# A hybrid mLSTM/HGRN2 encoder block in fp32: low gate weights stacked beside the high ones, sums moved from TensorE to VectorE, rows spread by DMA, two pairs of down slots

## Chip, cores and metric

The kernel runs on the eight cores of one Trainium2 chip. Each core computes 128 of the 1024 tokens, with no exchange between cores. The metric is the device time of the slowest core in microseconds: 865.88 us before the change (median of 3 runs, 865.74 to 867.11).

## What is computed

The reference is one layer in fp32, width D = 1024, 1024 tokens:

```python
z = rmsnorm(x, norm_mix_g)
proj = z @ w_in            # ml q,k,v,o, 16 gate columns, hg q, forget fwd and bwd, i, g, two merge gates
qk = silu(dwconv(ml_qk))   # width 3
h = mlstm(q, k, v, gates) forwards + backwards        # 4 heads of 256, states C and n, den = sum(scores) + w * (q . n)
y_m = head_rmsnorm(h) * sigmoid(ml_o)
o = hgrn2(q, 1 - f, v, log f) forwards + backwards    # 8 heads of 128
y_h = head_rmsnorm(o) * silu(hg_g)
x = x + (sigmoid(g_m) * (y_m @ w_bm) + sigmoid(g_h) * (y_h @ w_bh)) @ w_out
x = x + cross_attention(rmsnorm(x), rmsnorm(mem))     # 4 heads, 256 memory tokens
x = x + (gelu(dwconv(u @ w_up_a)) * (u @ w_up_g)) @ w_down,  u = rmsnorm(x)       # 2816 wide
return rmsnorm(x)
```

In mLSTM h_t = num / max(|den|, exp(-m_t)).

## The kernel before, in words

**Order.** The work is a hand-written list of steps, `STEPS` (L65 to L85). Every engine walks through the same list; a step's name and indices select what each engine does for it (`step` of TensorE, ScalarE and VectorE). TensorE counts `pe_done` at the end of a step. Step n writes PSUM pair `PAIR[n]`, in general n % 4 (two banks of 512 fp32); TensorE waits until the former user of the pair is evacuated (`free`). So an engine that is late holds TensorE up four steps later, or where a step waits for a semaphore of its own. Filler steps are put between dependent ones by their place in the list.

**Stage 1** (to `STAGE1`) works on all 1024 tokens, since every core needs the states that reach its own 128. Weights come in panels of 1024 x 256 fp32 (1 MB) by SyncE's queue into a ring `raw`. A product that needs the full precision of fp32 at the higher rate of fp32r is made of three: weights and tokens are split into a high and a low part (`split`: ScalarE copies the high part, VectorE subtracts for the low part; for tokens `zhi`, and `low(k)` for `zlo`), and hi.hi, hi.lo and lo.hi are added in PSUM. The step `gate` (L602) makes the 16 gate columns, in four groups of 4 within a 128-column tile (32 apart, `BWD`), for all tokens, six products of 512 columns for each of eight depth tiles k; in between it makes parts of the first value tile, `value_parts`, as filler. `WARM` (L56, L895) products of ones run ahead of it. VectorE adds eight squares (`add_squares`), a product with ones in the step `ssq` (L625) sums them over the partitions, ScalarE and VectorE make 1/rms of it (`norms`, L1489), which scales the gate rows `grow`. From these VectorE and ScalarE make the mLSTM weights `wcol`, decays, and three rows for each head and direction over the window (`rowr`, L1411): log weights, state weights and exp(-m). `rcol` (L631) turns 1/rms into columns. `Ktr` transposes the convolved keys, VectorE multiplies them with the weights (`kwn`), and `Kst` makes the states in a bank that VectorE has cleared (`clear`, L1639). This repeats for four heads, with HGRN2 (`In`, `Dtr`, `HGst`) in between.

**Stage 2** works on the own window of 130 tokens in plain fp32, where a matmul is two records in the trace. HGRN2 is a tree of seven levels (`hL`), mLSTM needs its rows on all partitions: the steps `mb` (L747) spread them with a selection matrix `sel` by 24 products, which VectorE adds to E or multiplies with q (`qw`), and ScalarE copies (`em`). `mSA` makes the scores; `mN` (L761), for each head j and direction, two tiles of the numerator and one of the denominator, three products each: `ones` with E, and two with the state sum n broadcast to 128 columns. VectorE divides (L1821). `hXA`, `hXB`, `hT` and `hx` are products of one or few columns for the window's ends. `msq` (L774), `hsq` and `ssm` (L780) sum squares with ones; `MG`, `BM`, `BH`, `OUT` are the merge.

**Cross attention and FFN.** The keys and values of the memory (`KX`, `VX`) use two slots of split halves (`whx`, `wlx`); a half is split when the one two before it is used (`half_before` L145, `FREED_BY`, `_LATER` L174). `n2` and `n3` (L817) sum the squares of x2; VectorE's `rms_tail` (L1440) makes 1/rms and, in the step KX(0,1) (L1885), u by eight products. The FFN is eleven rounds of `UA`, `UG` (up) and `DN` (down, L858), accumulated in one pair. The slots of `DN` are the same two; the last `DN` adds x2 by eight products with the identity ahead of its own (L861).

GpSimd multiplies the level products of the tree, and starts DMAs: the halo rows, `xw`, `xm` and `gfin`.

## Time and profile before

| | us |
|---|---|
| median of 3 runs | 865.88 |
| profiled execution | 864.07 |
| its span, slowest core | 862.3 |
| spans of the eight cores | 860.1 to 862.3 |
| TensorE busy | 843.4 (98%) |
| VectorE, ScalarE, GpSimd busy | 411.2, 288.7, 16.4 |
| DMA | 119.38 MB, mean 138 GB/s |

The span is that of core 4, from the first to the last instruction. A busy TensorE is not one at its peak: matmuls are pipelined, so the time from start to start counts, not the mean length. A granted clock of 1.00 in a stretch is 2.4 GHz, 0.50 is 1.2 GHz.

### The profile page before, as it was taken

The numbers are of one execution on the slowest core, as the hardware profiler recorded it, in microseconds if no ns is written. First come the engines' busy times: TensorE is split into PE (matmuls) and PEld (weight loads), VectorE is DVE, ScalarE is ACT, GpSimd is POOL, SyncE is SP. The second block draws the span as 40 slices with busy tenths as digits, with TensorE's granted clock in tenths as the row PEclk, the third lists the DMA queues.
The fourth block names the chain that finished last, engine by engine and source line by source line (L and its number), as shares of the span: only waits on it lengthen the run. The fifth ranks groups of instructions, "written<-read, shape, count | busy, mean of one in ns | idle before, by whom it ended". The sixth has DMA issues, their size and how long they took to land.

```text
span 862.3 us, 15086 instructions; the slowest of 8 cores (860.1 to 862.3 us)
## 1 busy us (share of the span) xinstructions
PE 843.4 (98%) x6348; PEld 801.8 (93%) x6348; DVE 411.2 (48%) x710; ACT 288.7 (33%) x475; POOL 16.4 (2%) x37
## 2 busy tenths in 40 slices
PE   5999999999999999999999999999999999999996
PEld 5888999989999899998999999999999998999995
DVE  4779751174411744117431777562525322465664
ACT  5672442235322153221522341051304333322333
POOL 0000000000000000000003000000000000000000
PEclk9999999999999999999999999899999999999998
DMA  8600321002210022100215865129897582999980
GB/s 249 191 35 0 107 90 50 1 2 93 104 50 1 1 99 98 50 1 1 106 42 166 271 216 190 50 81 288 252 291 245 188 245 58 311 341 340 336 276 25
DMA packets 19904, 119.38 MB, mean 138 GB/s; under 512 B 3674, under 2 KB 4314, under 8 KB 6398
## 3 DMA queue, kind: packets, MB, share of 16 engines
q1 hardware_dynamic: 18456, 115.76, 40.9%
q0 software_dynamic: 944, 2.13, 0.8%
q8 instruction: 51, 0.84, 0.4%
q10 hardware_dynamic: 438, 0.53, 0.2%
q14 instruction: 15, 0.12, 0.1%
HBM read 117.87 MB, written 0.52 MB: 137 GB/s over the span
## 4 chain that ended last, share of the span: by engine, by line
PE 90%; DVE 5%; ACT 2%; issue 2%; DMA 0%; DVEq 0%; ACTq 0%; POOL 0%
PE ps L498 84%; PE ps L591 4%; PE ps L596 2%; DVE wlo L1371 0%; ACT whi L922 0%; DMA hT<-in_key_mask 0%; DVE wlx L1371 0%; DVE kcv L1562 0%; DVE kcv L1564 0%; DVE grow L1497 0%; ACT grow L999 0%; ACT whx L922 0%; DVE kwn L1671 0%; DVE kpre L1544 0%; DVE gtmp L1397 0%
## 5 line engine op out<-in xcount | busy, mean ns | idle before, releaser
L498 PE MATMUL ps<-whi,zhi 128*128 128x256 f32 (+1 forms) x608 | 174.0, 286 | 0.0
L498 PE MATMUL ps<-wlo,zhi 128*128 128x256 f32 (+1 forms) x608 | 172.0, 283 | 0.0
L498 PE MATMUL ps<-whi,zlo 128*128 128x256 f32 (+1 forms) x608 | 172.0, 283 | 0.0
L498 PEld LDWEIGHTS ps<-wlo,zhi 128*128 128x128 f32 x608 | 116.6, 192 | 0.6 <-issue 0.2
L498 PEld LDWEIGHTS ps<-whi,zhi 128*128 128x128 f32 x608 | 116.6, 192 | 0.7 <-issue 0.2
L498 PEld LDWEIGHTS ps<-whi,zlo 128*128 128x128 f32 x608 | 116.6, 192 | 0.0
L1371 DVE TENSOR_TENSOR wlo<-raw,whi 128x1024 fp32r<-128x1024 f32 x40 | 48.6, 1224 | 137.0 <-ACT whi L922 136.8
L498 PE MATMUL ps<-zw,raw 128*128 128x130 f32 (+1 forms) x864 | 100.1, 275 | 0.0
L498 PEld LDWEIGHTS ps<-zw,raw 128*128 128x128 f32 x864 | 98.5, 191 | 0.3
L498 PE MATMUL ps<-zhi,whi 128*128 128x512 f32 x208 | 80.3, 392 | 0.0
L498 PE MATMUL ps<-zhi,wlo 128*128 128x512 f32 x208 | 79.7, 390 | 0.0
L498 PE MATMUL ps<-zlo,whi 128*128 128x512 f32 x208 | 79.7, 389 | 0.0
L498 PE MATMUL ps<-u,raw 128*128 128x128 f32 (+1 forms) x608 | 69.9, 274 | 0.0
L498 PEld LDWEIGHTS ps<-u,raw 128*128 128x128 f32 x608 | 69.2, 191 | 0.3
L922 ACT ACTIVATE whi<-raw 128x1024 fp32r<-128x1024 f32 x40 | 42.0, 1058 | 66.8 <-PE ps L498 63.7
L965 ACT ACTIVATE nat<-ps,rcol 128x256 f32<-128x256 f32 x56 | 22.2, 476 | 75.1 <-PE ps L498 74.7
L498 PEld LDWEIGHTS ps<-zhi,wlo 128*128 128x128 f32 x208 | 39.0, 188 | 8.3
L498 PEld LDWEIGHTS ps<-zlo,whi 128*128 128x128 f32 x208 | 39.1, 188 | 7.9
L498 PEld LDWEIGHTS ps<-zhi,whi 128*128 128x128 f32 x208 | 38.6, 188 | 7.3
L591 PE MATMUL ps<-nat,kwn 128*128 128x257 f32 (+1 forms) x224 | 38.4, 328 | 0.6 <-DVE ps L1642 0.6
L591 PEld LDWEIGHTS ps<-nat,kwn 128*128 128x128 f32 x224 | 33.7, 191 | 4.0 <-issue 1.1
L1371 DVE TENSOR_TENSOR wlx<-rawd,whx 128x1024 fp32r<-128x1024 f32 x22 | 26.8, 1225 | 7.7 <-ACT whx L922 7.7
(373 smaller groups left out, 1290.3 us busy)
## 6 DMA issues: line engine op xcount, KB each, us to landing
raw<-in_w_UG SPq DMA_DIRECT2D x11, 1024.0 KB, 10.4
rawd<-in_w_DN SPq DMA_DIRECT2D x11, 1024.0 KB, 9.0
raw<-in_w_MG SPq DMA_DIRECT2D x6, 1024.0 KB, 5.9
raw_late<-in_w_UA SPq DMA_DIRECT2D x6, 1024.0 KB, 10.5
raw<-in_w_UA SPq DMA_DIRECT2D x5, 1024.0 KB, 10.5
xall<-in_x_all SPq DMA_DIRECT2D x8, 512.5 KB, 12.4
raw<-in_w_K SPq DMA_DIRECT2D x4, 1024.0 KB, 4.7
raw<-in_w_B SPq DMA_DIRECT2D x4, 1024.0 KB, 7.6
```

The lines of the kernel that those rows point to most:

```text
L498: return pe.matmul(o, l, r, start=start, stop=stop)
L591: ins = pe.matmul(o, key(i), value(i), start=i == 0, stop=i == CHUNKS - 1, skip_group_check=True)
L596: return pe.transpose(o, i, ident[0:k, 0:k])
L922: A_(half_part(whi, w, j, h), half_raw(w, j, h), ACT.Copy).then_inc(hi_done, 1)
L965: line.free(A_(nat[:, c, 0:HD] if c < CHUNKS else (vA, iA)[v][:, heads], src, ACT.Copy, scale=rcol[:, c:c + 1]))
L1371: TT(half_part(wlo, w, j, h), half_raw(w, j, h), half_part(whi, w, j, h), ALU.subtract).then_inc(lo_done, 1)
```

## The change

- The low parts of the gate weights go into columns 4 to 7 of each group of 32, beside the high ones. Two products (with zhi and with zlo) take the place of three, for 16 instead of 24 pairs of them. ScalarE copies 40 rows; GpSimd moves rows 4 to 39 by DMA to rows 0 to 35 of another tile and adds them. The k=0 part of a value tile moves from `ssq` to `gate`. `WARM` is 4. VectorE's order of low parts and square adds is another.
- `rcol` uses eight transposes of one row. The clear for the first `Kst` stands ahead of VectorE's kwn product.
- `mb` is no step any more. GpSimd writes the rows to DRAM after `window_rows` and reads them back, repeated for each partition, into E, qw and em. What VectorE and ScalarE do with them is bound to the steps O(1), O(2) and hL(6).
- Denominators: VectorE makes `den_terms`, by two multiply-adds for each head and direction; TensorE sums them with one product instead of three. For the squares of mLSTM, of the memory and of x2, VectorE adds tiles ahead, and TensorE makes 4, 1 and 2 products instead of 8.
- HG(2) moves ahead of hT, MG(0) ahead of msq, n2 behind KX(0,1), u to KX(1,0), the square of the memory to MG(4).
- Odd `DN` have slots of their own, `whd` and `wld`, in the place of Kx and Vx; splits of `DN` move from UG to UA; x2 times identity moves into n3.

```diff
-WARM = 14
+WARM = 4
...
-          ("mc",), ("O", 1), ("mb", 0, 0), ("hL", 3), ("O", 2), ("mb", 0, 1), ("hL", 4), ("O", 3), ("mb", 2, 0), ("mb", 2, 1), ("hL", 5),
-          ("HG", 0), ("hL", 6), ("mb", 1, 0), ("mb", 1, 1), ("mSA",), ("HG", 1), ("hXA",), ("hXB",), ("hT",), ("hx",), ("mN", 0), ("mN", 1),
-          ("HG", 2), ("mN", 2), ("mN", 3), ("ho", 0), ("ho", 1), ("HG", 3), ("msq",), ("hsq", 0), ("hsq", 1)]
-STEPS += [("MG", j) for j in range(8)]
+          ("mc",), ("O", 1), ("hL", 3), ("O", 2), ("hL", 4), ("O", 3), ("hL", 5), ("HG", 0), ("hL", 6), ("mSA",), ("HG", 1), ("hXA",), ("hXB",), ("HG", 2), ("hT",), ("hx",), ("mN", 0), ("mN", 1),
+          ("mN", 2), ("mN", 3), ("ho", 0), ("ho", 1), ("HG", 3), ("MG", 0), ("msq",), ("hsq", 0), ("hsq", 1)]
+STEPS += [("MG", j) for j in range(1, 8)]
 STEPS += [("BM", 0), ("BM", 1), ("ssm",), ("BM", 2), ("BM", 3)] + [("BH", j) for j in range(4)] + [("OUT", j) for j in range(4)]
-STEPS += [("KX", 0, 0), ("n2",)] + [("KX", j, c) for j in range(4) for c in range(2) if j + c] + [("VX", 0), ("VX", 1)]
+STEPS += [("KX", 0, 0), ("KX", 0, 1), ("n2",)] + [("KX", j, c) for j in range(1, 4) for c in range(2)] + [("VX", 0), ("VX", 1)]
 STEPS += [("QX", j) for j in range(4)] + [("xsA",), ("VX", 2), ("xsB",), ("xtA",), ("VX", 3), ("xtB",), ("xa", 0), ("xa", 1)]
 STEPS += [("OX", j) for j in range(4)] + [("n3",)]
...
+ROW_WORK = {("O", 1): [(0, 0)], ("O", 2): [(0, 1)], ("hL", 6): [(1, 0), (1, 1)]}
...
+    if w == "DN" and j:
+        return ("DN", j - 2, h) if j > 1 else None
...
-_LATER = {("KX", 0): ("OUT", 2), ("VX", 2): ("QX", 2), **{("DN", i): ("UG", i) for i in range(DOWN)}}
+_LATER = {("KX", 0): ("OUT", 2), ("VX", 2): ("QX", 2), **{("DN", i): ("UA", i) for i in range(DOWN)}}
...
-                    pe.wait_ge(gate_hi, 1)
-                    hi, lo = half_part(whi, "gate", 0, 0), half_part(wlo, "gate", 0, 0)
+                    both = half_part(whi, "gate", 0, 0)
                     o = [two(n, HALF)[:, b] for b in range(2)]
                     t = [slice(b * HALF, (b + 1) * HALF) for b in range(2)]
                     for k in range(KT):
-                        if k == 2:
-                            pe.wait_ge(hi_done, 1)
+                        pe.wait_ge(*((gate_lo, k + 1) if k < 2 else (lo_done, 1)))
                         pe.wait_ge(z_hi, k + 1)
                         for b in range(2):
-                            mm(o[b], hi[:, k], zhi[:, k, t[b]], k == 0, False)
+                            mm(o[b], both[:, k], zhi[:, k, t[b]], k == 0, False)
                         pe.wait_ge(z_lo, k + 1)
                         for b in range(2):
-                            mm(o[b], hi[:, k], zlo[:, k, t[b]], False, False)
-                        pe.wait_ge(*((gate_lo, 1) if k < 2 else (lo_done, 1)))
-                        for b in range(2):
-                            ins = mm(o[b], lo[:, k], zhi[:, k, t[b]], False, k == KT - 1)
+                            ins = mm(o[b], both[:, k], zlo[:, k, t[b]], False, k == KT - 1)
+                        if k == 1:
+                            pe.wait_ge(lo_done, HALF_NO[("V", 0, 0)] + 1)
+                            value_parts(AT[("Vn", 0, 1)], "V", 0, 1, 0, (0,))
                         if 0 < k < KT - 1:
                             h, r = (k - 1) // 4, (k - 1) % 4
                             pe.wait_ge(lo_done, HALF_NO[("V", 0, h)] + 1)
                             value_parts(AT[("Vn", 0, 0)], "V", 0, 0, h, (r,))
                     return ins
                 if kind == "ssq":
-                    value_parts(AT[("Vn", 0, 1)], "V", 0, 1, 0, range(KT // 2)).then_inc(mid_step, 1)
+                    value_parts(AT[("Vn", 0, 1)], "V", 0, 1, 0, range(1, KT // 2)).then_inc(mid_step, 1)
                     pe.wait_ge(sq_used, KT)
                     for t in range(2):
...
-                        ins = mm(pair_of(n)[:, c:c + 1], rs[:, c * P:(c + 1) * P], ident[:, 0:1], True, True)
+                        ins = tr(pair_of(n)[:, c:c + 1], rs[0:1, c * P:(c + 1) * P])
...
-                        for i in range(3):
+                        for i in range(2):
                             o = two(n, 3 * WIN)[:, d, i * WIN:(i + 1) * WIN]
                             v = slice(j * HD + i * P, j * HD + (i + 1) * P)
-                            mm(o, vA[:, v] if i < 2 else ones[:], E[:, d, j], True, False)
+                            mm(o, vA[:, v], E[:, d, j], True, False)
                             for k in range(2):
-                                st = Cst[:, j, d, k, i * P:(i + 1) * P] if i < 2 else Cst[:, j, d, k, HD:HD + 1].to_broadcast([P, P])
-                                ins = mm(o, st, qw[:, d, 2 * j + k], False, k == 1)
+                                mm(o, Cst[:, j, d, k, i * P:(i + 1) * P], qw[:, d, 2 * j + k], False, k == 1)
+                    pe.wait_ge(den_in, 2 * (j + 1))
+                    for d in range(2):
+                        ins = mm(two(n, 3 * WIN)[:, d, 2 * WIN:3 * WIN], ones[:], den_terms[:, d, j], True, True)
                     return ins
                 if kind == "msq":
-                    pe.wait_ge(m_sq, 1)
+                    pe.wait_ge(m_sums, 1)
                     for h in range(ML_HEADS):
-                        for k in range(2):
-                            ins = mm(two(n, 2 * WIN)[:, h // 2, h % 2 * WIN:(h % 2 + 1) * WIN], ones[:], ym[:, 2 * h + k], k == 0, k == 1)
...
-                    pe.wait_ge(mem_sq, 1)
-                    for k in range(KT):
-                        ins = mm(pair_of(n)[:, 0:M], ones[:], Kx[:, k], k == 0, k == KT - 1)
-                    return ins
+                    pe.wait_ge(mem_sums, 1)
+                    return mm(pair_of(n)[:, 0:M], ones[:], Kx[:, 0], True, True)
...
-                    for k in range(KT):
-                        if k % 2 == 0:
-                            pe.wait_ge(nsq, (1 if kind == "n2" else 5) + k // 2)
-                        ins = mm(pair_of(n)[:, 0:WIN], ones[:], nrm[:, k], k == 0, k == KT - 1)
+                    if kind == "n3":
+
+                        m = AT[("DN", 0)]
+                        pe.wait_ge(free[PAIR[m]], TURN[m])
+                        for k in range(KT):
+                            pe.wait_ge(x2_done, 5 + k // 2)
+                            mm(pair_of(m)[:, k * P:(k + 1) * P], x2[:, k, 1:1 + OWN], ident[:], k % 4 == 0, False)
+                    pe.wait_ge(n_sums, 3 if kind == "n2" else 6)
+                    for k in range(2):
...
-                    if j == DOWN - 1:
-                        for k in range(KT):
-                            mm(pair_of(n)[:, k * P:(k + 1) * P], x2[:, k, 1:1 + OWN], ident[:], False, False)
...
+            pool.wait_ge(g_rows, 2)
+            pool.dma_start(grow_low, grow_both[ML_HEADS:, :, 0:SEQ]).then_inc(g_low, 16)
+            pool.wait_ge(g_low, 16)
+            pool.tensor_tensor(grow[:, :, 0:SEQ], grow[:, :, 0:SEQ], grow_low, ALU.add).then_inc(g_sum, 1)
...
+                if j == 1:
+
+                    pool.wait_ge(w_wm, 2)
+                    for d in range(2):
+                        for i, w in enumerate((WIN, WIN + 1, WIN)):
+                            pool.dma_start(row_dram[d * ML_HEADS:(d + 1) * ML_HEADS, i, 0:w], rowr[BWD * d:BWD * d + ML_HEADS, i, 0:w]).then_inc(rows_out, 16)
...
+            spread = lambda i, w: bass.AP(row_dram.tensor, i * (WIN + 1), [[0, P], [3 * (WIN + 1), 2 * ML_HEADS], [1, w]])
...
+            pool.wait_ge(pe_done, AT[("Q", 1)] + 1)
+            pool.dma_start(E[:].rearrange("p d h t -> p (d h) t"), spread(0, WIN)).then_inc(e_in, 16)
             pool.wait_ge(pe_done, AT[("hL", 1)] + 1)
+            pool.dma_start(view(qw, 0, [2 * WIN, 2 * ML_HEADS], [1, WIN + 1]), spread(1, WIN + 1)).then_inc(qw_in, 16)
+            pool.wait_ge(pe_done, AT[("hL", 3)] + 1)
+            pool.dma_start(em[:].rearrange("p d h t -> p (d h) t"), spread(2, WIN)).then_inc(em_done, 16)
...
+            add_squares(1)
             split("V", 0, 1)
+            add_squares(2)
             low(4)
-            add_squares(1)
+            add_squares(3)
+            low(5)
+            low(6)
+            add_squares(4)
+            low(7)
             for k in range(5, KT):
-                low(k)
-            for k in range(2, KT):
                 add_squares(k)
             split("K", 0, 0)
...
+            def denominator_terms(h):
+
+                for d in range(2):
+                    line.free(STT(den_terms[:, d, h], qw[:, d, 2 * h], Cst[:, h, d, 0, HD:HD + 1], E[:, d, h], ALU.mult, ALU.add))
+                dve.wait_ge(dve_line, line.n)
+                for d in range(2):
+                    STT(den_terms[:, d, h], qw[:, d, 2 * h + 1], Cst[:, h, d, 1, HD:HD + 1], den_terms[:, d, h], ALU.mult, ALU.add).then_inc(den_in, 1)
...
+                    elif a[1]:
+                        clear(AT[("Kst", 0, 0)], HD + 1)
...
+                    for h in range(2):
+                        denominator_terms(h)
...
+                        dve.wait_ge(e_in, 16)
...
+                    line(dve.tensor_copy(eh[:, d], view(qw, d * KT * WIN + WIN, [2 * WIN, ML_HEADS])))
+                    line(TT(odd, q_odd, even, ALU.mult))
+                    line(TT(even, q_even, even, ALU.mult))
...
+                    if j == 0:
+                        for h in range(2, ML_HEADS):
+                            denominator_terms(h)
...
+                elif (kind, *a) == ("MG", 4):
+                    dve.wait_ge(mem_sq, 1)
+                    for k in (4, 2):
+                        line(TT(Kx[:, 0:k], Kx[:, 0:k], Kx[:, k:2 * k], ALU.add))
+                    TT(Kx[:, 0], Kx[:, 0], Kx[:, 1], ALU.add).then_inc(mem_sums, 1)
...
+                    for q in {2: (1,), 3: (2, 3)}.get(j, ()):
+                        dve.wait_ge(nsq, 4 * i + q + 1)
+                        TT(nrm[:, 0:2], nrm[:, 0:2], nrm[:, 2 * q:2 * q + 2], ALU.add).then_inc(n_sums, 1)
+                        dve.wait_ge(n_sums, 3 * i + q)
...
-                elif kind == "KX" and (j, a[1]) == (0, 1):
+                elif kind == "KX" and (j, a[1]) == (1, 0):
```

## Rows read from the trace of the kernel before

**Rows 1.** The page, its first part: busy time, share of the span and instructions.
```profile
PE 843.4 (98%) x6348; PEld 801.8 (93%) x6348; DVE 411.2 (48%) x710; ACT 288.7 (33%) x475; POOL 16.4 (2%) x37
```

**Rows 2.** Timeline, VectorE and TensorE: start us, us, engine line, operation [idle before <-releaser].
```profile
49.61 2.29 DVE L1497 TENSOR_TENSOR grow<-grow,rs 36x2048 f32<-36x2048 f32 x1
...
104.53 1.76 PE L591 MATMUL ps<-nat,kwn 128*128 128x257 f32 x7 [0.65 <-DVE ps L1642]
```

**Rows 3.** Timeline of TensorE in the first 41 us.
```profile
8.82 6.13 PE L498 MATMUL ps<-ones 128*128 128x128 f32 x28 [8.82 <-issue]
...
33.06 0.63 PE L498 MATMUL ps<-zhi,whi 128*128 128x512 f32 x2
...
34.45 0.28 PE L498 MATMUL ps<-whi,zhi 128*128 128x256 f32 x1
...
40.20 1.88 PE L498 MATMUL ps<-rs,ones 128*128 128x512 f32 x4
```

**Rows 4.** Timeline of ScalarE, then VectorE, between 21 and 39 us.
```profile
21.71 1.15 ACT L1035 ACTIVATE zhi<-xall,col 128x1024 fp32r x1 [1.33 <-DMA xall<-in_x_all]
...
29.40 1.28 DVE L1459 SCALAR_TENSOR_TENSOR zlo<-xall,col,zhi 128x1024 fp32r<-128x1024 f32 x1 [1.04 <-ACT zhi L1035]
30.60 7.51 DVE L1464 TENSOR_TENSOR rs<-rs,sq 128x1024 f32<-128x1024 f32 x6
```

**Rows 5.** Timeline of GpSimd, then VectorE, between 465 and 472 us.
```profile
465.21 1.89 POOL L1342 TENSOR_TENSOR tot<-F 128x1024 f32<-128x1024 f32 x1 [4.34 <-ACTq L1305]
...
467.91 1.39 DVE L1603 TENSOR_TENSOR osb<-Y 128x1024 f32<-128x1024 f32 x1 [1.58 <-ACTq L1130]
```

**Rows 6.** DMA issues: count, KB each, median us from issue to landing.
```profile
xall<-in_x_all SPq DMA_DIRECT2D x8, 512.5 KB, 12.4
...
raw<-in_w_O SPq DMA_DIRECT2D x3, 1024.0 KB, 6.5
...
xw<-in_x_win POOLq DMA_DIRECT2D x1, 528.0 KB, 5.3
...
rows<-nat POOLq DMA_DIRECT2D x14, 1.0 KB, 1.5
```

**Rows 7.** Timeline of TensorE: mb, mN and the squares of the memory.
```profile
517.82 2.05 PE L498 MATMUL ps<-rows,Xf 36*128 36x130 f32 x16
...
543.66 0.40 PE L498 MATMUL ps<-E,ones 128*128 128x130 f32 x2
...
544.35 0.39 PE L498 MATMUL ps<-E,vA 128*128 128x130 f32 x2
...
610.27 3.62 PE L498 MATMUL ps<-Kx,ones 128*128 128x256 f32 x16
```

**Rows 8.** Timeline of VectorE: the first two heads of mN, and ahead of the merge.
```profile
546.62 0.17 DVE L1827 TENSOR_TENSOR ps<-ps,mht 128x6 f32<-128x6 f32 x1 [4.81 <-issue]
...
550.94 0.17 DVE L1827 TENSOR_TENSOR ps<-ps,mht 128x6 f32<-128x6 f32 x1
...
606.89 0.43 DVE L1859 TENSOR_TENSOR mg<-ps,sg 128x260 f32<-128x260 f32 x1 [19.07 <-PE ps L498]
```

**Rows 9.** Timeline of VectorE at the weights of cross attention.
```profile
657.20 2.21 DVE L1888 SCALAR_TENSOR_TENSOR u<-x,col,rs 128x130 f32<-128x130 f32 x8
659.33 1.22 DVE L1371 TENSOR_TENSOR wlx<-raw,whx 128x1024 fp32r<-128x1024 f32 x1
```

**Rows 10.** Timeline of TensorE: n3, and the last down product.
```profile
741.32 2.00 PE L498 MATMUL ps<-nrm,ones 128*128 128x130 f32 x16
...
849.77 1.95 PE L498 MATMUL ps<-ident,x 128*128 128x128 f32 x16
852.50 0.47 PE L498 MATMUL ps<-whx,hhi 128*128 128x512 f32 x1 [0.78 <-DVE wlx L1371]
```

**Rows 11.** Stretches of 1 us: PE, PEld, DVE, ACT, POOL busy (count), then granted clock, DMA share, GB/s.
```profile
536.00:537.00 1.00, 1.00 (x10) 1.00 (x10) 0.78 (x4) 0.00 (x0) 0.00 (x0) 0.93 0.73 197
...
543.00:544.00 1.00, 1.00 (x8) 1.00 (x7) 0.00 (x0) 0.00 (x0) 0.00 (x0) 0.66 0.00 0
```

More of the change, by code:

```diff
@@ L1471, in _ @@
             dve.wait_ge(gate_hi, 1)
[L1472 removed]
+            groups = lambda t: t.rearrange("p k (g n) -> p k g n", n=BWD)
+            both = groups(half_part(whi, "gate", 0, 0))
+            first_cols, more_cols = both[:, :, :, 0:ML_HEADS], both[:, :, :, ML_HEADS:2 * ML_HEADS]
+            weights = groups(wgr)[:, :, :, 0:ML_HEADS]
+            for k in range(2):
+                TT(more_cols[:, k], weights[:, k], first_cols[:, k], ALU.subtract).then_inc(gate_lo, 1)
             low(0)
             dve.wait_ge(hi_done, 1)
[L1475 removed]
+            for k in range(2, KT):
+                ins = TT(more_cols[:, k], weights[:, k], first_cols[:, k], ALU.subtract)
+                if k < KT - 1:
+                    line.free(ins)
+            ins.then_inc(lo_done, 1)
             low(1)
@@ L1937, in step @@
                         STT(y[:, c], pair_of(n)[:, c], fin[:, 0:1], gfin[:, c], ALU.mult, ALU.mult).then_inc(y_done, 1)
+                for row, d in ROW_WORK.get((kind, *a), []):
+                    step(n, "mb", row, d)
                 for h in FREED_BY.get((kind, *a), []):
```

123 lines of the change are left out of this document (61 added, 62 removed).

## The prediction

> **What bounds the kernel now.** I read the page first. TensorE is busy for 843 of 862 us, 98% of the span, and no other engine reaches half [rows 1]; so the time is, nearly, what TensorE is given to do, and an instruction taken from it is worth its own length unless another engine becomes late. Then I read the chain of waits for the places where TensorE is not its own bound. There is one long one: from the evacuation of the mean square at 42 us the chain runs over VectorE and ScalarE (norm, gate rows at 49.61, and so on) until VectorE clears a bank and TensorE, idle for 0.65 us, starts the first mLSTM state at 104.53 [rows 2]. From there the chain is TensorE almost to the end, with short breaks at the cross-attention weights and at the last down product. So three questions decide: how much work leaves TensorE, whether the start and that early chain move with it, and whether VectorE can follow where the work goes to it. The profiled execution is 864.07 us, a span of 862.3 and 1.8 around it; the median of the runs is 865.88, 1.8 more. The sum is made on the span and taken from both alike.
>
> **Start and gate stage.** The 14 warm-up products are 28 records in 6.13 us, 0.219 each, against 0.11 for such a record later: they run at 1.2 GHz, the later ones at 2.4 [rows 3, 7]. The gate step spends six products of 512 columns on a depth tile, 1.39 us for the last one (33.06 to 34.45) [rows 3], 0.23 each. The change needs four, as the low parts sit in unused columns of the same stationary tile: 16 x 0.23 = 3.7 us less. It also takes 12 products of 256 columns (of the 48 that fill 34.45 to 40.20, 0.12 each, so 1.4 us) out of the step behind and puts them into the gate step at k=1 as filler. And ten warm-up products go, 4.4 us at their pace. TensorE could thus begin at 10.6, but it can't run ahead of its operands: zhi(4) waits for its DMA and ends at 22.9, and zlo(7) ends at 30.7 [rows 4]. In VectorE's new order two square adds (1.25 each, 7.51 for six [rows 4]) and a split stand before low(4), which ends near 24.9, then low(5) at 27.4, low(6) at 28.6, one add, low(7) at 31.1. TensorE walked through this order ends the gate step near 32.5 instead of 34.45, and the shortened step behind it at 36.8 instead of 40.20: 3.4 us. The squares are all added by 34.9, ahead of that. If the array is still at 1.2 GHz until 18 us, the filler takes twice as long, but the same operands gate k=4, so the answer stays.
>
> **The early chain.** It starts with the mean square and so moves by 3.4 us. The low rows must now be added: ScalarE copies 40 rows instead of 36 (same length), GpSimd moves them by DMA and adds 2048 columns. Its add of 1024 columns took 1.89 us [rows 5], so 3.8; the DMA lies between the 1.5 us of a 1 KB copy and the 12.4 us of a half-megabyte load in the crowded start [rows 6]; the queues at 37 us are nearly free, which is nearer to the small one, so I take 4. Ready at 37.0 + 0.5 + 4 + 3.8 = 45.3; needed at 49.61 - 3.4 = 46.2. It fits by under 1 us; the far end of the DMA would cost 7.5 us.
> While GpSimd adds, VectorE refines the norm on that same chain. With GpSimd busy VectorE's 128x1024 add took 1.39 us instead of 1.23 or so [rows 5, 4]. The Trainium skill (GPSIMD Engine Reference, the table of the engine's interfaces) says that GpSimd shares its SBUF interfaces with VectorE and names instructions with two SBUF inputs as the ones that collide. By the row, some 3.8 us of overlap cost 0.5 us; by the shorter row alone, nothing. I take 0.5. The clear now stands ahead of the 1.0 us kwn product instead of behind it, so the bank is free 1.3 us sooner; TensorE's own arrival improves by 3.4 + 0.9 (eight transposes of 1 record for eight products of 2). Both meet near 100.4 instead of 104.53: **-4.1** (bounds -5.0 and, with the late DMA, +3).
>
> **Work that leaves TensorE later.** The 24 row-spreading products (mb): 16 records take 2.05 us with the drain of the last [rows 7], so 48 cost **-6.0**. Their place is taken by six small DMAs to DRAM in stage 1 and three spreads back of some 530 KB each, issued over 20 us ahead of their readers (O1, hL6, mN0); a spread is what the xw load is, 528 KB in 5.3 us, and a panel lands 6.5 us after its issue and is read some 10 us after it [rows 6], so TensorE's panels have slack and I cost the spreads at nothing. If their short rows held up two panels by 2 us beyond that slack, +4; a gain is excluded, since they only add traffic. On VectorE the E rows need one add of 520 columns instead of two of 260, and fewer qw products: no more work.
> Denominators: of six records (0.69 us, 543.66 to 544.35 [rows 7]) two stay, 0.22; 8 x 0.46 = **-3.7**. The squares of mLSTM: 8 records of 0.11, **-0.9**. Memory squares: 16 records take 3.62 us with the drain [rows 7], 2 stay: **-3.0**; their three adds on VectorE (2.4 us) fall into the 19 us in which it idles ahead of the merge [rows 8].
> VectorE pays in the mN stretch. One head takes it 4.3 us (546.62 to 550.94), and one multiply-add of 130 columns 0.28, as the eight of u in 2.21 us [rows 8, 9]. Each head adds four of those and two hand-overs, 1.3 us. TensorE needs 3.0 us a head now; VectorE has 4 x 4.3 + 2 x 1.3 between the first head's end and the last, and the bank of the last head comes free 22.8 us after mN starts, while TensorE has mN, ho, HG(3) done at 21.1. The moved MG(0) has to wait for that bank: **+1.7** in three pieces.
>
> **Weights of cross attention.** n2 loses 12 records, 1.3 us. But VectorE's norm tail, its 2.21 us of u and then the next split are the limit already: the split at 659.33, ready at 660.55 [rows 9], is what tile KX(1,1) waited for, some 0.5 us. With n2 one tile later, u stands ahead of the split for KX(2,0), which is ready 14.2 us after OUT ends; before, that tile started at 14.0. **0**: what is taken from n2 is waited out there.
>
> **Down products.** Before the last one TensorE spends 1.8 us on x2 times identity and 0.9 waiting, because the split waits for the slot of the product ahead: 849.77 to 852.50 [rows 10]. With a second pair of slots the split is early. But it moves to UA, between conv and the gate product on VectorE, 2.4 us of it, and the four steps from the gate product to hid's low part behind it (2.0 us together) end at 850.6, after the product before the last is done (849.77): the last one starts 1.8 us earlier, not 2.7. The identity products go to n3 (from 741.32 [rows 10]) and lie in front of its adds: two adds of 0.43 behind the last square end near 743.8, so n3 ends at 744.3 instead of some 743.1, +1.15. **-0.7** together. In the steady period VectorE's shift is covered, since its next reader is 10 us off.
>
> **Clock.** After 2.4 us of one-column products the granted clock fell to 0.50 and was back within the microsecond from 543 [rows 11]; 6.7 us at half pace cost some 3.3. HG(2) now stands behind these columns, and would be at half pace in place of mN: no change, with +-1.5. The Trainium skill (TensorE: Matmul & The Clock Gate, Part 1) says that first matmuls run at 1.2 GHz and that the number is run-variable, which speaks against a shorter warm-up: by it a rival follows below.
>
> **Sum.** -4.1 - 6.0 - 3.7 - 0.9 - 3.0 + 1.7 + 0 - 0.7 = -16.7 us; profiled execution 864.1 to 847.4, median **849.2**.
>
> **Rivals.**
> *All of it counts*: VectorE keeps up and the low rows cost nothing, so the 1.7 and 0.5 fall away and n2's 1.3 comes in: 865.9 - 20.2 = 845.7. For it: VectorE is 48% busy. Against: the 4.3 us a head. 0.10.
> *A new wait in the early chain or the middle*: the GpSimd sum is late by 2 to 7.5 us, or a second dip of the clock (3.3), or panels held up (4): 852 to 857, middle 854. For it: the slack of under 1 us; against: the queues are nearly idle there. 0.25.
> *The removed products were hidden*: no change, 865.9. 98% busy with a chain of TensorE speaks against. 0.04.
> *Slower: the array stays at 1.2 GHz after the short warm-up.* With four products it meets the gate step cold, with small gaps for operands. Its records from 14.71 to 40.20 are 25.5 us at 2.4 GHz, 21.8 after the cut; at half pace from 10.6 on they end at 54 instead of 36.8: +17.6, which makes 866.8, and more with each further us; over 868 if it lasts to 58. It decides from about 54 us on. Against: in this trace the clock rose within the 6.13 us of warm-up, and the new start keeps TensorE at work most of the time. In short of that, a rise by 18 us costs nothing. 0.03.
>
> **Numbers.** The forecast with its own bounds (846.5 to 852) has 0.58, the rivals 0.10, 0.25, 0.04 and 0.03. The range, 845 to 856, takes in most of the first two rivals and leaves out less than two in ten. About 0.2% (1.7 us) can be told from no change: faster 0.93, same 0.04, slower 0.03.
>
> **What would show it.** Right: the ones products of the mean square start near 36.8; the first state near 100.4; no records of rows times selection; pieces of idle TensorE ahead of mN(2), HG(3) and MG(0); a wait of about 2 us at KX(2,0); the last down product about 0.9 us after the one before; VectorE's share up. Wrong: GpSimd's add ends after VectorE's refine; a granted clock of 0.5 behind 20 us; TensorE waiting for a panel between 480 and 530; two dips of the clock near 525.

## The result, and the profile after

The changed kernel took 872.51 us (median of 4 runs, 871.43 to 873.60) beside 865.81 for the kernel before (864.08 to 867.11): a ratio of 1.0079, 95% interval 1.0056 to 1.0101. It is slower, by little but beyond the interval. The forecast was 849.2. The profiled execution took 873.60 us.

First, how long each core took, and its mean granted clock:

```profile
core 4: 871.5 us, clock 0.958
core 5: 871.5 us, clock 0.958
core 6: 855.4 us, clock 0.984
core 7: 850.7 us, clock 0.990
```

Before, all eight cores lay within 2.2 us of each other. Now cores 0 to 5 took 867 to 872 us, cores 6 and 7 851 to 855. The first part of the page, and its clock line, are of core 5:

```profile
PE 844.4 (97%) x6178; PEld 801.1 (92%) x6178; DVE 422.7 (48%) x736; ACT 286.0 (33%) x473; POOL 28.1 (3%) x48
...
PEclk8998999999999999999999998999999999888887
```

170 records fewer than in [rows 1], and yet TensorE is busy 1 us longer. The last six digits of the clock line say where. These are stretches of core 5, then of core 7 (TensorE's busy time and count first; the last three columns are granted clock, DMA share, GB/s):

```profile
740.00:760.00 20.00, 20.00 (x150) 19.47 (x149) 12.50 (x28) 7.30 (x10) 0.00 (x0) 0.87 1.00 333
760.00:800.00 40.00, 40.00 (x268) 38.42 (x266) 21.09 (x45) 8.94 (x13) 0.00 (x0) 0.81 0.88 297
800.00:850.00 50.00, 50.00 (x319) 47.37 (x318) 25.36 (x52) 12.27 (x18) 0.00 (x0) 0.81 0.70 233
```

```profile
740.00:760.00 20.00, 20.00 (x161) 19.13 (x160) 14.43 (x29) 5.98 (x9) 0.00 (x0) 1.00 0.99 326
760.00:800.00 40.00, 40.00 (x307) 37.80 (x306) 23.45 (x49) 10.91 (x16) 0.00 (x0) 1.00 0.98 338
```

From 745.3 to 746.5 us on, soon after the FFN begins, cores 0 to 5 are granted 0.81 of the clock until their last product, and from 760 to 800 us core 5 does 268 records where core 7 does 307. This is neither of the two levels of [rows 11]. It comes by pairs of cores (0 and 1, 2 and 3, 4 and 5), at the same time within some 0.2 us in a pair. From UA(0) to the last down product core 5 needs 126.7 us (737.85 to 864.52), core 7 110.0 (734.09 to 844.12). These 16.7 us are most of the 20.8 between the two spans; 3.5 more were there at the first state (107.92 against 104.40). In every one of the four executions two or three pairs had it; in the four of the kernel before, no time shows it.

For the rest of the text, an execution is called disturbed when one or more pairs of cores show this level, and undisturbed otherwise.

The second finding is the early chain. VectorE, then GpSimd, core 5:

```profile
45.71 1.23 DVE L1459 TENSOR_TENSOR sq<-sq 128x1024 f32<-128x1024 f32 x1
46.97 5.53 DVE L1460 SCALAR_TENSOR_TENSOR rs<-sq 128x1024 f32<-128x1024 f32 x1
52.65 2.28 DVE L1538 TENSOR_TENSOR grow<-grow,rs 36x2048 f32<-36x2048 f32 x1 [0.15 <-DVE rs L1460]
```

```profile
38.22 0.85 POOL L1335 DMA_DIRECT2D Sst<-grow  x1 [33.97 <-ACT grow L1288]
46.09 5.33 POOL L1337 TENSOR_TENSOR grow<-grow,Sst 36x2048 f32<-36x2048 f32 x1 [7.03 <-DMA Sst<-grow]
```

The same on core 7, VectorE twice, then GpSimd:

```profile
44.28 1.23 DVE L1460 SCALAR_TENSOR_TENSOR rs<-sq 128x1024 f32<-128x1024 f32 x1
50.02 2.29 DVE L1538 TENSOR_TENSOR grow<-grow,rs 36x2048 f32<-36x2048 f32 x1 [4.51 <-POOL grow L1337]
44.44 5.54 POOL L1337 TENSOR_TENSOR grow<-grow,Sst 36x2048 f32<-36x2048 f32 x1 [7.08 <-DMA Sst<-grow]
```

The refine (the three operations that sharpen 1/rms) ends with one that should take 1.2 us. On core 5 it began 0.9 us after GpSimd's addition, took 5.53, and ended 1.1 us after that addition: by these times it was not slowed, it stood until GpSimd was through, and then ran. On core 7 it began just ahead of the addition, took 1.23, and the multiplication of grow then waited 4.51 us for GpSimd. So grow starts as GpSimd ends (core 7, and five others), or one refine operation later (cores 5 and 6). On core 5 that is 52.65 against the 49.61 of [rows 2].

The start differs from core to core, so the better measure is the time from the ones products of the mean square to this multiplication. It is 9.4 us on every core of the kernel before, and 13.7 to 14.6 here.

TensorE's longest waits on core 5 (us in total, times, longest), and the rows of the main ones:

```profile
PE ps L512 <- issue: 11.4, 4, 8.5
PE ps L512 <- ACTq L978: 3.7, 1, 3.7
PE ps L512 <- ACT zhi L1045: 1.2, 1, 1.2
PE ps L512 <- DVEq L1867: 0.9, 1, 0.9
PE ps L609 <- DVE ps L1691: 0.8, 1, 0.8
```

```profile
64.85 0.80 PE L512 MATMUL ps<-zhi,whi 128*128 128x512 f32 x1 [3.68 <-ACTq L978]
...
537.26 5.74 PE L512 MATMUL ps<-zw,raw 128*128 128x130 f32 x32 [0.91 <-DVEq L1867]
553.44 0.71 PE L512 MATMUL ps<-X,ones 128*128 128x130 f32 x4 [0.15 <-DVE X L1686]
566.92 3.84 PE L512 MATMUL ps<-zw,raw_late 128*128 128x130 f32 x32 [0.48 <-DVEq L1882]
655.76 0.36 PE L512 MATMUL ps<-mhi,whx 128*128 128x256 f32 x1 [1.83 <-issue]
```

The wait at 64.85 is new and costs most: ScalarE can't empty the values' bank before it has 1/rms as columns, TensorE stands for 3.7 us, and its clock falls to 0.50 within that wait, for 6.8 us. All eight cores have this wait, of 3.7 to 4.5 us. The dip at 15.6 to 22.4 us is new too, behind the short warm-up:

```profile
16.00:22.00 6.00, 5.77 (x26) 5.68 (x27) 4.09 (x5) 6.00 (x7) 0.00 (x0) 0.50 0.99 331
...
63.00:70.00 7.00, 5.15 (x12) 4.09 (x13) 6.70 (x13) 5.48 (x10) 1.04 (x2) 0.53 0.00 0
```

The DMA spreads of the rows each took far longer than the load that I had taken for their measure [rows 6], and the weight panels beside them took longer too. That load itself, xw, now took 17.3 us beside them, for 5.3 before. No product waited for any of these:

```profile
raw<-in_w_HG SPq DMA_DIRECT2D x3, 1024.0 KB, 14.7
...
xw<-in_x_win POOLq DMA_DIRECT2D x1, 528.0 KB, 17.3
qw<-window_rows POOLq DMA_DIRECT2D x1, 524.0 KB, 16.0
E<-window_rows POOLq DMA_DIRECT2D x1, 520.0 KB, 13.8
```

### The profile page after: what moved, and what is told of

Same layout as the page of the kernel before. It is cut to its first block and busy times, and to the rows that moved or that the text cites. A ratio compares the mean times of both kernels' runs of the same rounds, so it can differ in the third digit from the quotient of the medians.

```text
span 871.5 us, 14777 instructions; the slowest of 8 cores (850.7 to 871.5 us)
## 1 busy us (share of the span) xinstructions
PE 844.4 (97%) x6178; PEld 801.1 (92%) x6178; DVE 422.7 (48%) x736; ACT 286.0 (33%) x473; POOL 28.1 (3%) x48
## 5 line engine op out<-in xcount | busy, mean ns | idle before, releaser
L512 PE MATMUL ps<-zw,raw 128*128 128x130 f32 (+1 forms) x864 | 102.2, 279 | 0.9 <-DVEq L1867 0.9
L512 PEld LDWEIGHTS ps<-zw,raw 128*128 128x128 f32 x864 | 100.4, 194 | 1.4 <-DVEq L1867 1.0
L512 PE MATMUL ps<-zhi,whi 128*128 128x512 f32 x208 | 82.5, 403 | 4.8 <-ACTq L978 3.7
L512 PE MATMUL ps<-u,raw 128*128 128x128 f32 (+1 forms) x608 | 80.1, 300 | 0.0
L512 PEld LDWEIGHTS ps<-u,raw 128*128 128x128 f32 x608 | 79.4, 215 | 0.4
L512 PE MATMUL ps<-zhi,wlo 128*128 128x512 f32 x192 | 75.7, 394 | 0.0
L512 PEld LDWEIGHTS ps<-zhi,wlo 128*128 128x128 f32 x192 | 36.6, 191 | 7.9
L609 PE MATMUL ps<-nat,kwn 128*128 128x257 f32 (+1 forms) x224 | 38.4, 327 | 0.8 <-DVE ps L1691 0.8
L512 PEld LDWEIGHTS ps<-u,raw_late 128*128 128x128 f32 x224 | 29.5, 214 | 0.4
```

The costliest lines, as they stand in the source:

```text
L512: return pe.matmul(o, l, r, start=start, stop=stop)
L609: ins = pe.matmul(o, key(i), value(i), start=i == 0, stop=i == CHUNKS - 1, skip_group_check=True)
```

## The experiments

Times of each kernel are compared with those of the kernel before, beside it on the same chip. The chips differ from group to group. Differences named "undisturbed" are those of medians of the undisturbed executions; in a disturbed one the level can also last longer than the FFN, which makes it 20 to over 100 us slower. The kernel before is disturbed too, in 17 of 63 executions over all chips, and on one chip in 5 of 7. None of these 17 was traced; the mean clocks of their pairs, down to 0.812 over a whole execution, are what tells of the level. The theories with letters are those of the expectations.

### Which part brings 0.81, first four

**b_downs_only**: the kernel before, with the change's down products (slots whd and wld, splits at UA, x2 times identity in n3).

> The kernel before with the change's down products alone: odd DN in slots of their own, the splits at UA, x2 times identity in n3. Theory A (the changed down products bring the granted clock of 0.81 that stands in the profile of the changed kernel from 746 us on): from about 745 us on several cores show 0.81, in pairs, and the time is 865.8 - 0.7 + 16 to 20, so 881 to 886. Theory B (the early part brings it: idle TensorE at 64 us and the dips of the clock) and theory C (the middle brings it: row spreads, denominators, the order around n2): no 0.81 on any core, and the step's own worth, -0.7 by my sum, -1.8 if n3 costs nothing: 864 to 865.5.

864.55 against 865.01 us, ratio 0.9999 (0.9988 to 1.0009); disturbed once in ten. The down products alone are worth nothing that can be measured, -0.5 by the undisturbed medians, and don't bring the level. Theory A falls as it stood.

**c_no_downs**: the changed kernel without them.

> The changed kernel with the down products as before (one pair of slots, splits at UG, x2 times identity ahead of the last). Theory A: no core at 0.81, and the time is that of the undisturbed cores of the changed kernel, 852 to 857 (spans 851 to 856). Theories B and C: still 0.81 from about 745 us on on most cores, 871 to 875.

860.29 us, ratio 0.9954 (0.9937 to 0.9971), no core at 0.81 in four executions: theories B and C, by which the early part or the middle is enough, fall too. But it isn't the 852 to 857 of theory A. TensorE waits 2.20 us at n3, since VectorE's adds now lie ahead of it, and its clock dips to 0.50 behind that wait on six of eight cores:

```profile
733.75 1.20 PE L508 MATMUL ps<-nrm,ones 128*128 128x130 f32 x4 [2.20 <-DVE nrm L1925]
```

**d_early_only**: the kernel before, with the early part of the change.

> The kernel before with the change's early part alone (stacked gate weights, low rows added by GpSimd, 4 warm-up products, VectorE's new order, transposes in rcol, clear ahead). Every theory: grow's multiplication near 52.7 instead of 49.6 us, TensorE idle 3 to 4 us near 64, a dip of the clock there, so 0 to +3 us of its own by the first state: 866 to 869. Theory B: besides, cores at 0.81 from about 745 us on, and 880 or more. Theories A and C: none.

868.31 us, ratio 1.0043 (1.0026 to 1.0060): +3.0 us undisturbed (867.94 against 864.98). The whole early part costs, where I had -4.1. Disturbed in two of six.

**e_no_early**: the changed kernel with the early part as before.

> The changed kernel with the early part as before (three gate products, 14 warm-up products, eight one-column products in rcol, the clear behind). Theory B: no core at 0.81, one dip of the clock at the window's ends, and a time of 850 to 853, which would be the fastest so far. Theories A and C: 0.81 from about 745 us on on most cores, 868 to 872.

One undisturbed execution, 853.72 us, -11.3; the other five had 0.81, three of them on cores 2 and 3 alone (in the profiled one from 737.0 and 737.3 us on). The time is 0.7 us above the 850 to 853 of theory B. Its claim on the level failed, as the level comes without the early part; and it came on fewer cores than theories A and C had it.

### Which part of it, second four

**a_split_ug**: one word of the changed kernel.

```diff
-**{("DN", i): ("UA", i) for i in range(DOWN)}}
+**{("DN", i): ("UG", i) for i in range(DOWN)}}
```

> The changed kernel with the splits of the down weights at UG again, second slots and x2 times identity in n3 kept. The 0.81 level needs the changed down products together with the middle, by the four kernels before. Theory P (what VectorE and ScalarE do beside the up products matters): no core at 0.81, 857 to 859. Theory Q (the passage into the FFN matters: the identity products fill TensorE's wait at n3): still 0.81 on most pairs, 871 to 875.

859.5 to 860.5 us in three executions, a little above the expected 857 to 859, and 876.9 and 877.8 in two, where the kernel before beside it was disturbed in five of seven. That chip can't tell P from Q. In its profile cores 4 and 5 had 0.81 from 95.0 to 254.7 us and full clock after: the level is not bound to the FFN.

**f_downs_sums**: b_downs_only, with two products in n2 and n3.

> The kernel before with the changed down products and with the squares of x2 added on VectorE, so that n2 and n3 have two products each instead of eight. Theory Q: this gives n3 the same passage as in the changed kernel (16 identity records, 0.3 us idle, 4 ones records, UA), so 0.81 from about 745 us on: 878 to 884. Theory R (0.81 needs the shorter work ahead of the FFN, the middle): no 0.81. Of its own the reduction of the sums gives 0 to -1.5 us: 863 to 865.

**r_f_again** is the same kernel on another chip:

> f_downs_sums unedited on another chip: the kernel before with the changed down products and the short n2 and n3. Theory Q: 0.81 in at least half of the executions, much more often than in the kernel before beside it. Theories T and Z: as often as in the kernel before. Without 0.81: 864 to 866.

The first was disturbed in five of six, the kernel before beside it in five of seven. The second was disturbed in three of twelve, against two of seventeen, and gained 0 us undisturbed (ratio 1.0001, 0.9990 to 1.0012). The short n3 alone doesn't bring the level in half of the executions, as theory Q had it.

**h_ident_last**: the changed kernel, x2 times identity back ahead of the last down product.

> The changed kernel with x2 times identity back ahead of the last down product; second slots and splits at UA kept. Theory Q: TensorE waits some 2.2 us at n3 again, a dip to 0.50 there on most cores, no 0.81; 858 to 861. Theory P: 0.81 stays, 871 to 876.

859.06 us undisturbed, disturbed three times in four on the same bad chip. Theories P and Q stay undecided.

**i_dve_add**:

```diff
-            pool.wait_ge(g_low, 16)
-            pool.tensor_tensor(grow[:, :, 0:SEQ], grow[:, :, 0:SEQ], grow_low, ALU.add).then_inc(g_sum, 1)
...
-                dve.wait_ge(g_sum, 1)
+                dve.wait_ge(g_low, 16)
+                line(TT(grow[:, :, 0:SEQ], grow[:, :, 0:SEQ], grow_low, ALU.add))
```

> The changed kernel with the low gate rows added by VectorE behind its refine instead of by GpSimd beside it (the DMA stays). Theory S (GpSimd's add and VectorE's refine hold each other up): the refine's last operation takes 1.2 to 1.4 us instead of 5.53, the added 2048 columns 2.3 to 2.5, and grow's multiplication starts near 50.8 instead of 52.65 us; 1.5 to 2 us of the early chain come back, or up to 3.5 with the dip near 64 us gone on some cores. Theory S' (the DMA is what is late, landing at 46): the refine is still long or the start stays at 52 or later. The 0.81 level stays as in the changed kernel by every theory (same FFN): 868 to 873.

855.78 and 855.87 us undisturbed, -9.6 against its own kernel before; disturbed in three of five. Its VectorE (core 1):

```profile
48.06 1.22 DVE L1458 SCALAR_TENSOR_TENSOR rs<-sq 128x1024 f32<-128x1024 f32 x1
49.43 2.29 DVE L1536 TENSOR_TENSOR grow<-grow,Sst 36x2048 f32<-36x2048 f32 x1 [0.15 <-DVE rs L1458]
51.75 2.29 DVE L1537 TENSOR_TENSOR grow<-grow,rs 36x2048 f32<-36x2048 f32 x1
```

Theory S holds: 1.22 in place of 5.53, no wait for the DMA on this core, and the dip near 64 us is gone on all eight cores. The 51.75 is later than the expected 50.8, as this core's ones products came late, at 40.02. From the ones products to the multiplication of grow it takes 11.7 us on all eight cores: 2.0 to 2.8 less than in the changed kernel, and 2.3 more than in the kernel before, which is the length of the added operation.

### The changed kernel again, and three others

**j_after_again**: unedited.

> The changed kernel itself, unedited, beside the kernel before on the same chip. Theory T (0.81 is a level that any of these kernels can be given, by pairs of cores and by chance; the kernel before had it too beside the last four kernels, at 883 to 884 with one pair): some executions without it, with all cores at 850 to 856 and a time of 856 to 858, so -8 to -9 us against executions of the kernel before without it. Theory U (the changed kernel brings it on itself): at least one pair at 0.81 in nearly every execution, again 871 to 875, while the kernel before stays free of it.

Three executions took 857.63, 857.98 and 858.01, all cores at 850.7 to 855.9 and clocks of 0.984 to 0.993; three took 873 to 874, each with cores 6 and 7 at 871 to 872. Ratio of the undisturbed 0.9909 (0.9890 to 0.9929), -7.9 us. So apart from the third clock level the change makes this kernel faster, by half of what was forecast.

**l_middle_only**: the kernel before, with the middle alone.

> The kernel before with the middle alone: rows spread by DMA, denominators, sums of squares on VectorE, fillers, n2 behind KX(0,1). No early part, down products as before. My sum gives it -6.0 - 3.7 - 0.9 - 3.0 + 1.7 = -11.9; what is seen in the kernel without the early part (-11.3 in its one execution without 0.81) less the -0.5 of the down products gives -10.8; a dip to 0.50 near 735 as in the kernel without the down products takes 1.7 back. 853 to 856 against 865 in executions without 0.81. Theory T: 0.81 as often as in the kernel before beside it.

857.46 us, ratio 0.9908 (0.9893 to 0.9923): -8.4, where 853 to 856 was expected; undisturbed in all five. The 2.20 us at n3 stand there too, and a dip behind.

**m_clear_first**: e_no_early with the transposes in rcol and the clear ahead.

> The changed kernel with the gate stage, the warm-up and GpSimd's sum as before, but eight transposes in rcol and the clear ahead kept. By my sum these two are worth 0.9 and up to 1.3 us: 851.5 to 853 in executions without 0.81. If the array is bound elsewhere by then (the state waits for the clear no longer, but for the product ahead): 853 to 854.

852.95 and 854.05 us undisturbed, -12.4; disturbed in four of six.

**n_dve_warm14**: i_dve_add with

```diff
-WARM = 4
+WARM = 14
```

> The changed kernel with the low gate rows added by VectorE and with 14 warm-up products. Theory V (the short warm-up costs: half pace until 20 to 23 us on most cores makes the gate step late): the granted clock is 1.00 from about 15 us on, the ones products of the mean square start 1 to 2 us earlier (37 to 38 us), and 854 to 855. Theory W (operands gate the step anyway): 38.9 as in the changed kernel, 855.5 to 857.

854.77 us, ratio 0.9872 (0.9854 to 0.9890), -11.1; undisturbed in all four. The time and the ones products of core 1, at 37.89, are as theory V has them. But over the eight cores they start at 36.98 to 39.34, with a median of 38.4, and in the changed kernel with its four warm-up products at 36.24 to 39.81, with a median of 38.2. So the rows don't show that the longer warm-up makes the gate step earlier. **s_n_again**, the same on another chip:

> n_dve_warm14 unedited, the changed kernel with VectorE's sum and 14 warm-up products. Theories Q and Z: it has the same n3 and FFN as the control and gets 0.81 as often, so that none in four was chance. Theory T: as the kernel before. Without 0.81: 854 to 856.

854.22 to 855.36 us undisturbed, ratio 0.9875 (0.9850 to 0.9900); disturbed in two of five. The medians of all its executions, disturbed ones too, are 854.77 and 855.36 us, below the 865.8 and 872.5 of the two kernels.

### The passage into the FFN

**o_full_n3**: m_clear_first with eight ones products in n3, and **q_m_again**, m_clear_first unedited beside it.

> The changed kernel without its gate stage, warm-up and GpSimd sum (as m_clear_first), and with eight ones products in n3 again, so that the stretch from the identity products to UA is that of the kernel with the down products alone. Of its own +1.3 us against m_clear_first: 854 to 855.5 in executions without 0.81. Theory Q (the short n3 makes the 0.81 level likelier): in at most one in five executions. Theory T (any of the kernels can be given it, with a chance of the chip's and not of the kernel's): as often as in the control and in the kernel before beside it. Theory Z (a program with the middle's shorter work before a dense FFN gets it, whatever n3 is): as often as the control, more often than the kernel before.

> m_clear_first unedited, as the control on the same chip. 852.5 to 854 in executions without 0.81; theories Q and Z: 0.81 in at least half of its executions; theory T: as often as in the kernel before beside it.

The control was disturbed in seven of seven, with 869 to 871 us in five of them; o_full_n3 in three of six, 854.69 us undisturbed (ratio 0.9878, 0.9854 to 0.9903). The kernel before: two of seventeen. Theory T, that the kernel has no part in the chance, can't be held against seven of seven. Whether the longer n3 of o_full_n3 helps, three of six can't tell.

**t_new_slots_no_ident** and **u_ident_old_slots**: q_m_again with one of the two parts of the down change each.

> q_m_again with x2 times identity back ahead of the last down product; second slots and splits at UA kept. TensorE waits some 2.2 us at n3. Theory Q' (the filled wait at n3 makes the 0.81 level likely, since TensorE then enters the FFN straight out of the products of cross attention): in at most one execution in five. Theory P' (the slots and the earlier splits do it): in at least half. Without 0.81: +1.5 to +2.5 us against q_m_again's undisturbed cores, so 854.5 to 856.5.

> q_m_again with one pair of down slots and the splits at UG as before; x2 times identity kept in n3. Theory Q': the 0.81 level in at least half of its executions, one pair at 867 to 869. Theory P': in at most one in five. Without 0.81: 0.5 to 1 us more than q_m_again's undisturbed cores, as the last down product waits for its split: 853.5 to 855.

Disturbed in one of six and three of eight, on a chip where the kernel before was in six of eleven. So neither half made the level likelier there than in the kernel before. The whole, q_m_again, was not run on that chip, so this is no test of Q' against P'. Undisturbed 855.1 us (-9.9; 0.9892, 0.9875 to 0.9909) and 856.4 (-8.6; 0.9903, 0.9885 to 0.9920), the second 1.4 above what was expected. With old slots and the identity products gone from ahead of the last down product, nothing covers its split any more:

```profile
842.99 0.47 PE L506 MATMUL ps<-whx,hhi 128*128 128x512 f32 x1 [2.56 <-DVE wlx L1389]
```

## Why the prediction was wrong, point by point

**The clock step failed: it had no third level.** That makes the sign: 872.5 against 858.0 without it, 14.5 us, and 873.8 against 858.0 within j_after_again. My clock step knew two levels and came to "no change, with +-1.5"; my slower rival was the array staying at 1.2 GHz after a short warm-up, which "decides from about 54 us on". That did not happen: the dip behind the warm-up ended by 24 us on every core. The 0.03 for a slower kernel came true by another way than the one it stood for.

What can be said of the cause is a count of disturbed executions. The changed kernel 7 of 10, e_no_early and m_clear_first (twice) together 16 of 19; the kernel before 17 of 63, and on the chips of e_no_early and m_clear_first (with its first four executions) 6 of 45. The middle with the old down products 0 of 9 (c and l); the down products without the middle 1 of 10, and with the short sums of n2 and n3 5 of 6 on the chip with 5 of 7 and 3 of 12 on another; the early part alone 2 of 6; either half of the down change with the middle 4 of 14 on a chip where the kernel before had 6 of 11. So in these kernels the middle and the whole down change together raise the chance, and no count shows that one alone does. It is a count and no more: the two halves were not run beside the whole, and against a plain rule stand n_dve_warm14 (with s_n_again), which has both and was disturbed in 2 of 9, and the chips, which differ. What in the combination does it (the steps of load, or their timing against each other) was not shown, and stays open.

The Trainium skill (TensorE: Matmul & The Clock Gate, Part 1) describes a peak-current limiter that takes a whole die to 13/16 of the clock once three of its cores run dense matmuls, and holds it while that lasts. The level agrees: 0.81 in the rows. The rest agrees only in part, and where it differs the runs decide. Cores 6 and 7 kept full clock beside 4 and 5 of their die; cores 4 and 5 of a_split_ug came back to full clock at 254.7 us with the products going on; and 46 of 63 executions of the kernel before, on eight busy cores, show no such level. That current is what brings it, no run here shows.

**The early chain**, forecast -4.1, measured +3.0 (d_early_only). This is the larger half of what the sum missed. From the ones products to grow's multiplication it takes 13.7 to 14.6 us where the forecast left it at the 9.4 of before. Three of its terms failed. The DMA: I took 4 us, "nearer to the small one" of 1.5 and 12.4; issue to landing was 7.8 us on core 5, up to 9.7 on other cores, and up to 10.8 in d_early_only. That "the queues at 37 us are nearly free" holds only as the move starts; other loads went on beside it, as the stretch shows (core 5 of the changed kernel):

```profile
38.00:46.00 8.00, 8.00 (x59) 7.04 (x58) 2.74 (x3) 5.69 (x5) 0.85 (x1) 1.00 0.62 172
```

GpSimd's addition: twice the 1.89 us of [rows 5] is 3.8; it took 4.60 to 5.63. Ready was forecast for 45.3; on core 7, the earliest, the addition ended at 49.98. And the 0.5 us for contention had the wrong form: 5.53 in place of 1.22. The Trainium skill (SBUF — State Buffer, SBUF: two separate sides) says that GpSimd and a VectorE instruction with two inputs in SBUF hold a shared pair of ports by an exclusive lock for a whole instruction, so that the other stands. The trace agrees: the refine's operation began at 46.97, GpSimd's addition ended at 51.42, and the operation at 52.50, 1.1 us later. My row of 1.39 against 1.23 could not show it. The addition of 1.89 us in [rows 5] had ended at 467.10, before VectorE's began at 467.91, and what GpSimd did beside it were six short multiplications:

```profile
467.18 4.06 POOL L1342 TENSOR_TENSOR tot<-tot 128x512 f32<-128x512 f32 x6
```

The rival "a new wait in the early chain or the middle", 2 to 7.5 us, had the place and the size; the undisturbed 858.0 is 1 us above its 852 to 857.

The gate step forecast is hit on some cores and missed on others. The ones products were to start at 36.8, 3.4 us earlier than on core 4 of the kernel before [rows 3]. They start at 36.24 and 36.42 on cores 7 and 3, at 37.08 on core 1, and at 38.16 to 39.81 on the other five (core 5: 38.93); by the medians of eight cores 2.2 us are gained (38.2 against 40.4). "The answer stays" if the array is at half pace until 18 us fits core 7, whose dip ended at 18.3; on cores 4, 5 and 6 it lasted to 22 or 23, and they are the latest. So the term is right as work, and 1.2 us short by the medians.

What the parts of the early chain cost: putting GpSimd's addition on VectorE takes at least 2.0 us out of the chain (13.7 to 11.7) and was worth 1.7 in the time (i_dve_add -9.6, the changed kernel -7.9, on two chips). With 14 warm-up products besides, it was 3.2 on one chip (n_dve_warm14 -11.1, j_after_again -7.9); what of that is the warm-up's is not shown. What still separates these from m_clear_first's -12.4 was not taken apart: VectorE's addition puts 2.3 us on the chain, and the shorter gate step takes some off.

**Middle and down products**, forecast -11.9 and -0.7, -12.6 together; measured -11.3 (e_no_early). With the 7.1 us of the early chain, the 1.3 us missed here make 8.4 of the 8.8 between the forecast -16.7 and the undisturbed -7.9. The terms, read in an undisturbed execution of the changed kernel (j_after_again, core 3; TensorE):

```profile
531.11 4.34 PE L512 MATMUL ps<-Xx,Y 128*128 128x1 f32 x32
536.52 5.83 PE L512 MATMUL ps<-zw,raw 128*128 128x130 f32 x32 [1.07 <-DVEq L1867]
...
604.83 0.59 PE L512 MATMUL ps<-Kx,ones 128*128 128x256 f32 x2
...
732.94 1.95 PE L512 MATMUL ps<-ident,x 128*128 128x128 f32 x16
735.21 0.71 PE L512 MATMUL ps<-nrm,ones 128*128 128x130 f32 x4 [0.33 <-DVE nrm L1937]
...
843.13 0.50 PE L512 MATMUL ps<-whx,hhi 128*128 128x512 f32 x1 [0.59 <-DVE hlo L1988]
```

- mb, denominators and mLSTM squares: right as a sum, within 0.8 us. The memory's products start 5.4 us earlier than in [rows 7], though the first state was 2.6 us later on this core: 8.1 us are gained between the two, where -6.0 - 3.7 - 0.9 + 1.7 makes 8.9. Memory squares, -3.0: right, 0.59 us for 3.62.
- VectorE as the bound of mN, +1.7 in three pieces: 0.15 and 0.48 us, and a wait ahead of HG(2) in place of the third, 0.65 to 1.8 us over the cores, for the bank of mSA, which I had not seen. HG(2) also takes the half pace, 5.83 us, as forecast.
- n2 and KX, 0: the wait at KX(2,0) was forecast at about 2 us, 1.83 is there.
- Down products, -0.7: 0.99 us from the product before the last to the last, 0.59 of them idle (0.9 forecast), and -0.5 alone. With the middle they are worth 2.9 (l -8.4, e -11.3, on two chips and with one undisturbed execution of e), for the identity products fill the 2.20 us that VectorE's adds open at n3. I had counted these adds as +1.15 behind the identity products, and not what the adds cost without them.
- The spreads cost nothing, as forecast, though each took 13.0 to 16.0 us and not 5.3. As the xw load took 17.3 beside them, it is the crowd of transfers that was left out, and not the likeness to that load that was wrong. The 20 us of lead carried it.

Of the list of what would show it, the records of rows times selection, the waits at HG(3)'s place and KX(2,0), and the last down product came as said; the ones products (on five of eight cores) and the first state (104.40 to 108.77 for 100.4) did not. Two of the signs of being wrong came: GpSimd's addition ended after the refine on six of eight cores, and on the other two the refine stood until it ended; and the clock was at 0.5 behind 20 us.

## What to carry to other kernels

Two engines that stand for each other, as GpSimd and VectorE do here, can't be overlapped by their average lengths: put a GpSimd operation where VectorE is idle, or give VectorE the work. A sum moved off TensorE still has to end before its reader: price the adds that then lie between the last operand and the product, and keep a filler for them. Compare a stage over all eight cores before one core's time is taken for its price. And look at the clock of every core ahead of any stage time, and repeat the unedited kernel: here a third clock level, by pairs of cores, decided the sign of a change that is 8 us faster without it.

## What the runs showed of the hardware that was not expected

- A granted clock of 0.81 for a pair of cores, with the other pair of the same die at 1.00; onset within some 0.2 us in the pair, some 4 us (q_m_again, a_split_ug, e_no_early) or 9 us (the changed kernel) after UA(0) starts; 159.7 us long where it ended before the kernel did.
- That level costs less than its share of the clock (1/0.81 is 1.23): a down product of 512 columns starts every 0.26 us on core 5 and every 0.23 on core 7, and from UA(0) to the last down product it is 126.7 us for 110.0.
- A short warm-up that ends in a dip: core 5 was at 0.50 from 15.6 to 22.4 us, around and behind waits of 1.15, 0.73 and 0.60 us. Core 7's dip lasted from 14.9 to 18.3, and the rows of cores 1 and 3 show none.
- A move of 288 KB between partitions by GpSimd's queue took 7.8 to 10.8 us from issue to landing over the cores of two kernels; on core 5, with 7.8, the DMA moved 172 GB/s in all meanwhile.
- The clock dips fall differently on the cores of one execution: the spans of j_after_again lie 4.8 us apart, those of m_clear_first 1.5.
